# Two transformer blocks on one core: activation tables loaded by hand, with Ln and Exp from one table set

### Which function is being tuned?

```python
def rms_norm(x, g):
    xf = x.astype(jnp.float32)
    y = xf * lax.rsqrt(jnp.mean(xf * xf, axis=-1, keepdims=True) + EPS)
    return (y * g.astype(jnp.float32)).astype(x.dtype)

# first block: three attentions beside each other, then an MLP
h = rms_norm(x, norm_mix[layer]);  proj = h @ w_in[layer]
aq, ak, bq, bk, cq, ksel, kwin ...   # each head of 64: rms_norm(head, gain)
kc = rms_norm(compress_blocks(...))  # compress_blocks: gelu (by Tanh) between two products
oa = rms_norm(oa, diff_subln[layer]) * (1.0 - lam_init)
gate = sigmoid(mg);  x = x + sum(gate * (branches @ w_branch)) @ w_out
x = x + square(relu(rms_norm(x) @ w_up)) @ w_down

# second block, layer 0: gated linear attention beside dense attention; layer 1: windowed attention
g = log_sigmoid(z) / 16;   decays = exp(cumulated g)
o = rms_norm_2(o, gain) * silu(r)
hid = silu(h @ w_gate) * (h @ w_up)  # each of 16 experts, after each layer
```

### What does the change do?

```diff
+NORM_SET, SIGMOID_SET, SILU_SET = "natural_log_exp_and_others", "sigmoid_and_others", "silu_and_others"
...
# derive
+                act.preload_act_table_set(NORM_SET)
                 act.wait_ge(f["summed"].sem, f["summed"].value(1))
                 act.activation(exps[:, :], core.bank(4, P, 2), ACT.Exp).then_inc(f["exped"].sem, 1)
+                act.preload_act_table_set(SIGMOID_SET)
                 act.activation(sig[:, :], par("c"), ACT.Sigmoid).then_inc(f["silued"].sem, 1)
+                act.preload_act_table_set(NORM_SET)
...
# compress
+                act.preload_act_table_set(SIGMOID_SET)
                 act.activation(CG[:, :, :], CG[:, :, :], ACT.Sigmoid).then_inc(f["silued"].sem, 1)
                 act.wait_ge(f["squared"].sem, f["squared"].value(1))
                 act.activation(t[:, :], t[:, :], ACT.Tanh, scale=math.sqrt(2 / math.pi)).then_inc(f["exped"].sem, 1)
+                act.preload_act_table_set(NORM_SET)
                 act.wait_ge(f["summed"].sem, f["summed"].value(1))
...
# branches
+                act.preload_act_table_set(SIGMOID_SET)
                 for i in range(24):
...
                     act.activation(SG[:, i % 2, :], core.bank(i % 2), ACT.Sigmoid).then_inc(f["silued"].sem, 1)
+                act.preload_act_table_set(NORM_SET)
...
# silu_r, in even_layer
+                    act.preload_act_table_set(SIGMOID_SET)
                     for h in range(4):
                         act.activation(core.H[:, h, :], GR[:, h, :], ACT.Sigmoid).then_inc(f["silued"].sem, 1)
+                    act.preload_act_table_set(NORM_SET)
...
# experts (runs twice)
+                    act.preload_act_table_set(SILU_SET)
                     turned(0, 0, 0, first=True)
...
                     y_half(i, u, 0)
+                    act.preload_act_table_set(NORM_SET)
                     for n in range(1 - U, 1):
                         act.wait_ge(f[f"y_stored{(u + n) % U}"].sem, loaded("y_stored", i, u, n))
```

### Where does the old version spend its time?

One profiled execution on the slowest core, in us unless ns is written; L12 is line 12 of the kernel. 1 busy time (PEld: TensorE's weight loads), 2 busy tenths in 40 slices (PEclk: granted clock), 3 DMA queues, 4 the chain that ended last, 5 costly groups with the idle time before them and its releaser, 6 DMA issues. The chain is left out here.

```text
span 3461.5 us, 29134 instructions
## 1 busy us (share of the span) xinstructions
PE 3061.1 (88%) x9912; PEld 1697.5 (49%) x9913; DVE 1128.4 (33%) x2740; ACT 797.2 (23%) x1583; POOL 128.9 (4%) x168
## 2 busy tenths in 40 slices
PE   3998999989989999987899996949997789986996
PEld 1446666634434433434575573544443358843443
DVE  0001545301124656542352622131113236512112
ACT  1531434420011000005251304011110435411110
POOL 0000000000000000000000000011111000002110
PEclk9996758699999999999899855969998889987998
DMA  7413000001123444440000002148923100016952
GB/s 192 100 41 128 13 16 13 4 25 73 73 97 120 172 170 175 166 161 31 1 1 1 0 1 97 37 158 311 347 94 109 37 1 1 1 59 229 362 203 106
DMA packets 53111, 339.67 MB, mean 98 GB/s; under 512 B 8990, under 2 KB 11920, under 8 KB 35584
## 3 DMA queue, kind: packets, MB, share of 16 engines
q1 hardware_dynamic: 31376, 273.69, 21.8%
q0 software_dynamic: 13088, 36.85, 3.1%
q10 hardware_dynamic: 8528, 27.57, 2.0%
HBM read 296.79 MB, written 40.24 MB: 97 GB/s over the span
## 5 line engine op out<-in xcount | busy, mean ns | idle before, releaser
L184 PE MATMUL banks<-H,ring 128*128 128x512 f32 (+3 forms) x1840 | 764.8, 573 | 67.7 <-PEq L325 22.2
L184 PEld LDWEIGHTS banks<-H,ring 128*128 128x128 f32 (+1 forms) x1840 | 350.1, 191 | 474.3 <-issue 465.6
L184 PE MATMUL banks<-gate_up_w,H 128*128 x800 | 354.9, 597 | 0.1
L184 PEld LDWEIGHTS banks<-gate_up_w,H 128*128 128x128 f32 x800 | 149.4, 192 | 169.6 <-issue 169.4
L184 PE MATMUL banks<-hidden,ring 128*128 128x512 f32 x512 | 223.6, 597 | 7.5 <-PEq L213 7.5
L184 PE MATMUL banks<-down_w,hid_t 128*128 x400 | 180.0, 593 | 2.0 <-DVE hid_t L1997 2.0
L184 PEld LDWEIGHTS banks<-hidden,ring 128*128 128x128 f32 x512 | 97.3, 191 | 134.2 <-issue 134.2
L496 PE MATMUL banks<-YS,Q 64*128 64x256 f32 (+3 forms) x256 | 133.8, 620 | 4.7 <-PEq L867 3.6
L184 PE MATMUL banks<-ring,H 128*128 128x128 f32 (+3 forms) x480 | 123.4, 421 | 7.5 <-PEq L325 7.5
L260 DVE SCALAR_TENSOR_TENSOR mlp_down_scaled<-ring,silu_c,mlp_down_scaled 128x512 f32<-128x512 f32 x182 | 128.7, 749 | 3.2
L1990 DVE TENSOR_TENSOR hid<-silu_a,banks 128x256 f32<-128x256 f32 x50 | 21.1, 421 | 328.7 <-ACT silu_a L2057 229.1
(11 more groups left out here) (394 smaller groups left out, 3855.5 us busy)
## 6 DMA issues: line engine op xcount, KB each, us to landing
ring<-in_weights SPq DMA_DIRECT2D x70, 2048.0 KB, 9.8
gate_up_w<-in_experts SPq DMA_DIRECT2D x32, 2048.0 KB, 13.7
down_w<-in_experts SPq DMA_DIRECT2D x32, 1024.0 KB, 9.1
y_rows<-H ACTq DMA_DIRECT2D x50, 512.0 KB, 8.6
h_rows<-rt_rows SPq DMA_DIRECT2D x10, 512.0 KB, 3.3
bias_tables<-table_ac SPq DMA_DIRECT2D x1, 3840.0 KB
bias_tiles<-bias_tables SPq DMA_DIRECT2D x12, 256.0 KB, 2.7
bias_tables<-table_b SPq DMA_DIRECT2D x1, 2560.0 KB
```

What stands on the lines that cost most here:

```text
L184: last = pe.matmul(out, lhsT, rhs, start=n == 0, stop=n == len(pairs) - 1)
```

### How fast was the old version?

| | us |
|---|---|
| median of 3 runs | 3460.23 (3456.34 to 3463.82) |
| profiled execution, first to last instruction (its span, taken as its own time) | 3461.5 |
| PE matmul busy | 3061.1 (88%) |
| DVE busy | 1128.4 (33%) |
| ACT busy | 797.2 (23%) |
| GpSimd busy | 128.9 (4%) |

### What did the forecast say?

ACT bounds nothing as a whole; its loads cost time where PE's gaps end with an ACT chain. Waits of 53.1 us plus 6.3 us of clock make 59.4 us, giving 3401 us, range 3374 to 3426 us.

### What happened to the run time?

The edit saved 1.6% of the run time.

The changed kernel takes 3406.11 us (median of 4 runs, 3400.49 to 3411.81), the kernel before 3459.82 in the same session: a ratio of 0.9842, 95% interval 0.9827 to 0.9857. The forecast was 3401, and the range holds the result. The profiled execution took 3406.95 us, its span is 3404.5, so span to span the gain is 57.0 us where 59.4 were forecast. By the medians it is 53.7 us, where the forecast said 59.

The account below looks back on a forecast made before the run.

Parts of the forecast that it names:

- the first kind of place: Long stretches of products: ACT idles 3.19 us before each square, waiting for PE, so loads there cost nothing.
- the third: Places where tiles are there already, `norm_a` and `norm_g`: no product hides the loads, and ACT is the bound.
- The price of a load, 1.30 us: On ACT: a load that nothing hides costs 1.30 us, and 0 where ACT would have waited anyway.
- The rival of 2.66 us a switch: Each load on ACT also drains something unseen, 1.36 us more for about 41 loads: 3345 us, chance 0.02.
- `normalise`, the ends, `compress`, the decays: Gains from loads removed: six `normalise` calls 8.4 us, ends of three projection blocks 15.1, `compress` 1.8, linear attention's decays 1.3.
- `norm_a`, 9.8: In `norm_a`, four tiles take 8.1 us without loads instead of 17.96: 9.8 us less.
- `norm_g`, 16.7: In `norm_g`, eight tiles take about 14.3 us from first Ln to last Exp instead of 31.0: gain 16.7 us.
- I take the first, since the long sum shows the lower level: In `norm_g`, chose a gain of 16.7 us at TensorE's lower clock over 19.2 at the higher.
- I count these back: 6.3 us: Behind three projection blocks, PE gaps of about 2.7 us keep the upper clock, regaining 1.9, 1.8 and 2.6 us.
- The rival that the clock gives nothing back: PE restarts at the lower level all the same; only the 53.1 us of waits are gained: 3407 us, chance 0.12.
- neither rival: Attentions' clock levels better, 50 us less, 3351 us, chance 0.09; or `attn_c` worse, 31 us more, 3432 us, chance 0.07.
- The added loads at 0: Loads added in `derive`, `branches`, `silu_r` and both `experts` cost 0 each; if all open, 6.5 us.

Follow-up runs that it names:

- e2_products: Changed kernel with two table loads per pair put back in `head_normed` where it has products (39 pairs, 78 loads): 3421.95 us.
- e3_tiles: Changed kernel with two loads per pair put back where tiles are there already, `norm_a` and `norm_g` (24 loads): 3434.36 us.
- e1_two_sets: Changed kernel with the two old sets loaded ahead of each Ln and each Exp behind one: 3466.43 us, ratio 1.001 to the kernel before.
- e11_ahead_of_ln: Changed kernel with one load ahead of the Ln of each of the 60 pairs of `head_normed` and `normalise`, none ahead of the Exp: 3427.53 us.
- e5_after_again: The changed kernel run again without an edit: 3400.79 us, ratio 0.9839 to the kernel before.
- e7_filled: Changed kernel with unused matmuls (three times 512 columns) filling PE's gap at the end of three projection blocks: 3400.74 us.
- e8_filled_gla: Changed kernel with four unused matmuls of 512 columns filling PE's 3.4 us gap ahead of the linear attention `gla`: 3396.71 us.
- e10_gla_dense: Changed kernel with four unused matmuls ahead of `gla` and one of 256 columns in each of its 48 steps: 3364.63 us, ratio 0.9729.
- e12_best: Changed kernel with unused matmuls in the three projection gaps, behind `norm_a`, ahead of `gla` and in each `gla` step: 3356.21 us, ratio 0.97.
- the experiment meant for it: Changed kernel with each added load written twice; the trace still had 13 loads, as many as the changed kernel: 3406.47 us.
- e9_all_gaps: Changed kernel with unused matmuls in the three projection gaps and ahead of `gla`, plus two behind `norm_a`: 3388.8 us, ratio 0.98.

### Why was the prediction right, and where it missed?

**What bounds the kernel: right.** The load on ACT counts where a gap of PE ends with an ACT chain. e2_products shows the first kind of place (some 66 of 78 loads free) and the ends, e3_tiles the third.

**The price of a load, 1.30 us: right**, from the timeline of before alone (e1_two_sets, e3_tiles). The rival of 2.66 us a switch is out: e3_tiles would have stood at 3466 us, and stood at 3434, and `norm_g` is as long with loads that change the set as with loads that don't.

**`normalise`, the ends, `compress`, the decays: right** to 0.7 us each; e11_ahead_of_ln shows the split into 0.1 and 1.3.

**`norm_a`, 9.8: mis-sized by 0.7** in the first trace, plus 0.8 behind it. With its waits gone the last sum (1.99 us for two matmuls, ACT waiting 0.84) and the restart met the lower level. In e5_after_again the block with its restart gained 9.95.

**`norm_g`, 16.7: mis-sized**, 19.6 measured. The step "I take the first, since the long sum shows the lower level" failed: the level of before was itself made by the loads, as the traces with and without them show (e3_tiles). Both numbers of the forecast exist: the waits of 1.05 us in e7_filled, their absence in the changed kernel.

**TensorE's clock, "I count these back: 6.3 us": wrong as a step.** The price was right (6.35 us when filled), the rule taken from one gap of `norm_o` was not. 2.7 us of standing still led to the lower level in all three places of the first trace, in two of e5_after_again and of e8_filled_gla. 1.7 us came back. The trace of before already held the other case, in `norm_e` (timeline, PE, and stretches): a gap of the same 3.12 us as in `norm_o`, and a clock that fell behind the restart. The prediction names it under its rival and takes the sum from the first.

```profile
1561.69 4.94 PE L423 MATMUL banks<-norm_e_squares,con 128*128 128x256 f32 x13 [3.12 <-ACT norm_e_squares L409]
...
1561.00:1563.00 2.00, 1.23 (x5) 0.78 (x5) 1.63 (x3) 1.50 (x5) 0.00 (x0) 1.00 0.00 0
1563.00:1565.00 2.00, 2.00 (x6) 1.14 (x7) 2.00 (x4) 1.11 (x3) 0.00 (x0) 0.61 0.00 0
```

The rival that the clock gives nothing back named 3407 us, and the median is 3406. It was nearer in its mechanism; that the numbers agree so closely is luck, since it lacks the 2.9 us that `norm_g` gained beyond the forecast and the 1.8 us of the other blocks. The Trainium skill, "TensorE: Matmul & The Clock Gate", section "What's actually happening", has the clock's monitor run freely, so that the moment of a change depends on how it lies to the work. The traces agree: the same gap of 2.77 us left 32 matmuls at 15.43 us in one execution and at 13.97 in another.

**The attentions: neither rival came.** They were priced at 50 us better and 31 worse. With the same instructions they took 336.7 to 351.0 us in fourteen traces (from PE's first matmul of `attn_a` to the first square of `norm_a`), and 348.85 in the changed kernel against 347.39. What decides between these is open. Their start differs in all of them, and no run moved the start alone; but e10_gla_dense and e12_best start them at 328.44 and 328.62 us, and need 346.64 and 336.70.

**The added loads at 0: held**, on timelines and steps; the experiment meant for it tested nothing.

### What carries over to other kernels?

Count a table load only where the engine that waits has nothing else to do: of 120 loads saved, 155 us of ACT, a little over a third counted in the end. When two functions alternate, look for a set that has both before looking for a better order. A TensorE clock that is shown at the lower level in a stage may be the result of what you are about to remove, so both levels belong into the sum; and a stage of small matmuls at the lower level, PE busy all the time, can be worth more than the change at hand: here 48 unused matmuls of 256 columns gained 30 us.

### What was not expected of the hardware?

`gla` ran at a granted clock of 0.50 with PE shown busy 10.00 of 10 us, and a filled gap ahead of it did not hold the upper level (it fell 14 us into `gla`, once 11), but one more matmul, of 256 columns, in each step did, for 107 us. Standing still for 2.60 to 2.77 us took the clock down at some restarts and not at others of the same kernel; 0.30 us never did in the nine restarts that the traces of e7_filled, e9_all_gaps and e12_best show. And a stage without any edit, the attentions, differed by 14 us between kernels.
